# Decay exponents of four heads from 48 rows, in two matmuls on separate row halves, and a new order in the second phase

**Trace summary.** The page is one execution under the profiler, slowest core; times in us unless marked ns, Lnnn a source line. Parts: engine busy times, 40 slices in busy tenths (PEclk is TensorE's granted clock), DMA queues, the critical chain, the costliest instruction groups (busy, mean ns, idle before and its releaser), DMA issues.

```text
span 1254.3 us, 23416 instructions; the slowest of 8 cores (1246.4 to 1254.3 us)
## 1 busy us (share of the span) xinstructions
PE 1132.1 (90%) x6913; PEld 582.3 (46%) x7042; DVE 924.9 (74%) x1392; ACT 752.0 (60%) x1337; POOL 380.1 (30%) x270
## 2 busy tenths in 40 slices
PE   5887899999999999999977799999999999999886
PEld 4333444444444444444464354444444444445443
DVE  3574797878778786978774677777777777778884
ACT  3562755656555655555552567777777777777753
POOL 2321030211202020302141124444444444444644
PEclk9888999999999999999978799999999999999998
DMA  9999573738374663624335946564646565656534
GB/s 236 237 188 189 149 172 105 178 101 197 81 184 123 145 158 107 164 73 111 93 100 145 286 111 174 141 174 140 173 141 174 140 174 140 157 140 174 140 118 152
DMA packets 216191, 190.79 MB, mean 152 GB/s; under 512 B 86794, under 2 KB 190114, under 8 KB 213892
## 3 DMA queue, kind: packets, MB, share of 16 engines
q1 hardware_dynamic: 201662, 179.14, 52.5%
q0 software_dynamic: 13888, 10.00, 7.1%
q10 hardware_dynamic: 518, 0.15, 0.1%
HBM read 111.92 MB, written 70.41 MB: 145 GB/s over the span
## 4 chain that ended last, share of the span: by engine, by line
PE 51%; issue 15%; DVE 13%; ACT 10%; DMA 7%; SPq 1%; POOL 1%; DVEq 1%; ACTq 0%; another core or an unknown queue 0%; POOLq 0%
PE R L606 23%; PE R L1197 9%; PE MO L1306 6%; DVE acc L859 5%; DMA Wg<-w_in 4%; PE MO L1314 3%; ACT junkB L1421 2%; PE R L1218 2%; DMA Wst<-gmlp_ws 2%; DMA Wz<-w_in 1%; PE R L1229 1%; DVE XR L1517 1%; ACT Mt L1395 1%; DVE XR L1510 1%; PE MO L653 1%
## 5 line engine op out<-in xcount | busy, mean ns | idle before, releaser
L859 DVE SCALAR_TENSOR_TENSOR acc<-raw,cst,acc 128x512 f32<-128x512 bf16 (+1 forms) x324 | 267.7, 832 | 84.4 <-ACT raw L754 52.4
L936 POOL TENSOR_TENSOR aTr<-mx,ug 128x512 bf16<-128x512 f32 (+1 forms) x72 | 91.0, 1263 | 396.5 <-DVE mx L897 396.5
L606 PE MATMUL R<-xT,Wx 128*128 128x512 bf16 (+1 forms) x843 | 190.2, 372 | 9.1 <-ACT xhat L731 8.1
L746 ACT ACTIVATE acc<-R,cst 128x512 f32<-128x512 f32 (+1 forms) x108 | 81.0, 750 | 138.2 <-PE R L606 137.9
L1642 POOL TENSOR_TENSOR XR<-XR,nf_bc 128x1024 f32<-128x1024 f32 x34 | 79.9, 2352 | 274.0 <-ACT XR L1425 274.0
L606 PE MATMUL R<-xT,Wu 128*128 128x512 bf16 (+1 forms) x565 | 133.0, 378 | 10.2 <-DMA Wu<-w_in 9.3
L1306 PE MATMUL MO<-Wo,aT 128*128 128x512 bf16 x511 | 123.1, 383 | 15.7 <-DVE CBm L1495 10.1
L606 PE MATMUL R<-xT,Wg 128*128 128x512 bf16 (+1 forms) x566 | 131.6, 374 | 4.2 <-DMA Wg<-w_in 3.8
L1197 PE MATMUL R<-xT,Wz 128*128 128x512 bf16 (+1 forms) x573 | 125.4, 373 | 3.5 <-ACT silz L1389 3.0
L1314 PE MATMUL MO<-Wo,bT 128*128 128x512 bf16 x542 | 123.0, 379 | 1.4 <-DVE XR L1510 1.2
L606 PEld LDWEIGHTS R<-xT,Wx 128*128 128x128 bf16 x864 | 82.2, 99 | 86.2 <-issue 11.6
(11 more groups left out here) (245 smaller groups left out, 1874.5 us busy)
## 6 DMA issues: line engine op xcount, KB each, us to landing
XF<-xp SPq DMA_DIRECT2D x32, 512.0 KB, 5.2
XR<-xp SPq DMA_DIRECT2D x32, 512.0 KB, 4.5
yp<-XR SPq DMA_DIRECT2D x32, 512.0 KB, 2.7
actd<-actb SPq DMA_DIRECT2D x96, 128.0 KB, 2.2
aT<-atd SPq DMA_DIRECT2D x17, 512.0 KB, 5.6
atd<-aTr SPq DMA_DIRECT2D x64, 128.0 KB, 3.1
xTd<-xT SPq DMA_DIRECT2D x8, 1024.0 KB, 5.7
xT<-xTd SPq DMA_DIRECT2D x8, 1024.0 KB, 6.7
```

What stands on the lines that cost most here:

```text
L606: ins = nc.tensor.matmul(ring[k % 6][:, 0:T], lhsT=W[:, kk, c * 128:(c + 1) * 128], rhs=X[:, kk, 0:T], start=(kk == 0), stop=(kk == 7))
L746: nc.scalar.activation(out=acc[:, c % 3, 0:T], in_=P, func=AF.Identity, scale=cwb[:, c, 3:4], bias=cwb[:, c, 4:5])
L859: ins = nc.vector.scalar_tensor_tensor(out=A, in0=src, scalar=cwb[:, c, k:k + 1], in1=A, op0=ALU.mult, op1=ALU.add)
L936: aT_ready.inc(nc.gpsimd.tensor_tensor(out=aTr[h % 4][:, 0:T], in0=mx[:, h % 2, 0:T], in1=ug[h % 2][:, 0:T], op=ALU.mult))
```

**Timings so far.**

| what | value |
|---|---|
| times, three runs | 1255.13, 1342.42, 1358.75 us |
| the profiled execution: time, span | 1255.31 us, 1254.3 us |
| TensorE matmul busy | 1132.1 us (90%) |
| VectorE, ScalarE, GpSimd busy | 924.9, 752.0, 380.1 us |
| chain that ended last: TensorE, issue, VectorE, ScalarE, DMA | 51, 15, 13, 10, 7% |
| 760 to 1150 us: TensorE busy, ScalarE busy, granted clock | 369.44, 278.57 us of 390; 1.00 |

**Task.**

```python
a_cum = cumsum(dt * a)                       # per head, in chunks of 64
l_dec = exp(where(causal, a_cum[l] - a_cum[s], -inf))
cb    = einsum('bclgn,bcsgn->bclsg', cm, bm)
y     = einsum('bclsg,bclsge,bcsgep->bclgep', cb, l_dec, xdt) \
      + einsum('bclgn,bcgepn,bclge->bclgep', cm, h_in, exp(a_cum))
y     = rms_norm((y + xs * d_skip) * silu(z), norm_w)
out   = rms_norm(x + concat([gmlp, y]) @ w_out, norm_f_w)
```

**Modification.** The exponents of four heads come from 48 rows in place of 128: 32 rows of a mask by groups of four tokens, 8 rows and 8 rows of the two parts of the decays (a value in two pieces, times ones). The tables of two sets of four heads stand at partitions 0 to 47 and 64 to 111, and the two matmuls of a `decay` call use one each and write one bank each. `VA` and `sel` exist twice, at partitions 0 to 31 and 32 to 63, and `expo` alternates between them. `Rfl` shrinks from 2048 to 1024 columns and the zeroed buffer in HBM with it; it is loaded in four transfers instead of two, and `LG` and `VA` in six per pair of tiles instead of two. The `decay` calls move behind `out_a` and between the two `z_block`s, and `final` on ScalarE moves ahead of `rstd2`.

```diff
-RDW = 16 * (2048 + 128)
+RDW = 16 * (512 + 128)
...
-            def decay(t, g, b):
+            def decay(t, j):
                 f, r = t // 2, t % 2
...
-                pe.wait_ge(*read_Q[b])
-                D_full.inc(nc.tensor.matmul(Q[b], lhsT=LG[f % 2][:, 128 * r:128 * r + 128], rhs=Rfl[t % 2][:, 512 * g:512 * g + 512],
-                                            start=True, stop=True))
-                read_Q[b] = (L_ready, 4 * t + g + 1)
+                for b in range(2):
+                    pe.wait_ge(*read_Q[b])
+                for b in range(2):
+                    rows = slice(64 * b, 64 * b + 48)
+                    D_full.inc(nc.tensor.matmul(Q[b], lhsT=LG[f % 2][rows, j, 128 * r:128 * r + 128], rhs=Rfl[t % 2][rows, 512 * j:512 * j + 512],
+                                                start=True, stop=True))
+                    read_Q[b] = (L_ready, 4 * t + 2 * j + b + 1)
 
             def expo(t):
...
                 for b in range(2):
                     pe.wait_ge(*read_P[b])
-                    for q in range(4):
+
+                for q in range(4):
+                    for b in range(2):
                         k = 4 * b + q
-                        ins = nc.tensor.matmul(P[b][:, q * 128:(q + 1) * 128], lhsT=sel[:, k * 128:(k + 1) * 128],
-                                               rhs=VA[f % 2][:, 128 * r:128 * r + 128], start=True, stop=True)
-                    E_full.inc(ins)
-                    read_P[b] = (E_ready, 2 * t + b + 1)
+                        rows = slice(32 * b, 32 * b + 32)
+                        ins = nc.tensor.matmul(P[b][:, q * 128:(q + 1) * 128], lhsT=sel[rows, k * 128:(k + 1) * 128],
+                                               rhs=VA[f % 2][rows, 128 * r:128 * r + 128], start=True, stop=True)
+                        if q == 3:
+                            E_full.inc(ins)
+                            read_P[b] = (E_ready, 2 * t + b + 1)
...
                 if t + 1 < 34:
                     cb(t + 1, 0)
-                    decay(t + 1, 0, 1)
                 if t < 34:
                     inner(t, 0)
-                if t + 1 < 34:
-                    decay(t + 1, 1, 0)
                 if t >= 1:
                     out_a(t - 1, 0)
                 if t + 1 < 34:
-                    decay(t + 1, 2, 1)
-                    decay(t + 1, 3, 0)
+                    decay(t + 1, 0)
                 if t < 32:
                     z_block(t // 4 + 1, 2 * (t % 4))
+                if t + 1 < 34:
+                    decay(t + 1, 1)
+                if t < 32:
                     z_block(t // 4 + 1, 2 * (t % 4) + 1)
...
                 if t + 1 < 34:
                     eexp(t + 1)
+                if 2 <= t < 32:
+                    final(t - 2)
                 if 1 <= t < 35:
                     rstd2(t - 1)
...
-                if 2 <= t < 32:
-                    final(t - 2)
```

More of the change, by code:

```diff
@@ L134, in build_nc @@
         diagD = sb("diagD", (128, 8, 128), BF16)
-        sel = sb("sel", (32, D), BF16)
+        sel = sb("sel", (64, D), BF16)
+        krow = sb("krow", (8, 1024), BF16)
         RmB = sb("RmB", (64, 16), BF16)
@@ L190, in build_nc @@
         tails = sb("tails", (128, 12, 12), F32, esA)
-        zer = sb("zer", (128, 544), BF16, esA)
+        zer = sb("zer", (128, 160), BF16, esA)
         ss = sA[:, 0:8]
@@ L305, in build_nc @@
         xtok = [Wvf[:, 3072:5632].rearrange("p (r c) -> p r c", c=1280), None]
-        LG = [Wvf[:, 5632:5888], None]
-        VA = [Wvf[0:32, 5888:6144], None]
-        Rfl = [Wvf[:, 6144:8192], None]
+        LG = [v3(Wvf[:, 5632:6144], 256), None]
+        VA = [Wvf[0:64, 6144:6400], None]
+        Rfl = [Wvf[:, 6400:7424], None]
         def act_squares(m, i):
@@ L559, in dve_setup @@
             step(nc.vector.tensor_copy(out=RmB[:], in_=RmF[:]))
-            step(nc.vector.tensor_copy(out=v3(sel[:], 64), in_=RmF[0:32, :].unsqueeze(2).to_broadcast([32, 16, 64])))
+            step(nc.vector.tensor_copy(out=v3(sel[:], 64), in_=RmF[:].unsqueeze(2).to_broadcast([64, 16, 64])))
+            step(nc.vector.memset(krow[:, 512:1024], 1.0))
+            step(nc.vector.tensor_copy(out=v3(krow[0:8, 0:512], 128), in_=RmF[0:8, 0:4].unsqueeze(2).to_broadcast([8, 4, 128])))
             dve.wait_ge(ld_bc, 48)
@@ L575, in build_nc @@
         DVE_CC = DVE_ROWS + 1 + 1 + 8
-        DVE_PRO = DVE_CC + 2 + 2 + 1 + 8
+        DVE_PRO = DVE_CC + 4 + 2 + 1 + 8
         def freed(m, n):
@@ L944, in sp_ag @@
             for s in range(2):
-                dst = rd[4 * m:4 * m + n, s, :].rearrange("t (r c) -> r t c", c=2176)[:, :, 0:128]
+                dst = rd[4 * m:4 * m + n, s, :].rearrange("t (r c) -> r t c", c=640)[:, :, 0:128]
                 st_ag.inc(nc.sync.dma_start(out=dst, in_=v3(Vag[16 * s:16 * s + 16, 0:T], 128)))
@@ L981, in sp_dec @@
             tk = slice(512 * m + c0, 512 * m + c0 + 256)
-            ld_dec[s].inc(nc.sync.dma_start(out=LG[s][32:64, :], in_=agd[32:64, tk]))
-            ld_dec[s].inc(nc.sync.dma_start(out=VA[s], in_=agd[0:32, tk]))
+            if f < 2:
+                for g in range(2):
+                    ld_dec[s].inc(nc.sync.dma_start(out=LG[s][64 * g + 32:64 * g + 40, :, :], in_=v3(krow[:, 512:1024], 256)))
+            for g in range(2):
+                for q in range(2):
+                    p0 = 64 * g + 40 + 4 * q
+                    ld_dec[s].inc(nc.sync.dma_start(out=LG[s][p0:p0 + 4, :, :],
+                                                    in_=agd[32 + 16 * q:48 + 16 * q, tk].rearrange("(b g r) c -> g r b c", g=2, r=4)[g]))
+            for q in range(2):
+                ld_dec[s].inc(nc.sync.dma_start(out=VA[s][32 * q:32 * q + 32, :], in_=agd[0:32, tk]))
         def sp_half(f):
@@ L1004, in sp_rfl @@
             sp.wait_ge(st_ag, ST_AG * (t // 4 + 1))
-            for s in range(2):
-                ld_rfl[t % 2].inc(nc.sync.dma_start(out=Rfl[t % 2][16 * s:16 * s + 16, :],
-                                                    in_=rd[t, s, 0:32768].rearrange("(r c) -> r c", c=2048)))
+            if t < 2:
+                for g in range(2):
+                    for q in range(2):
+                        p0 = 64 * g + 40 + 4 * q
+                        ld_rfl[t % 2].inc(nc.sync.dma_start(out=v3(Rfl[t % 2][p0:p0 + 4, :], 512),
+                                                            in_=krow[0:4, 0:512].unsqueeze(1).to_broadcast([4, 2, 512])))
+            for g in range(2):
+                for q in range(2):
+                    p0 = 64 * g + 32 + 4 * q
+                    src = rd[t, q, :].rearrange("(b g x) -> g b x", g=2, x=2560)[g][:, 0:2048].rearrange("b (r c) -> r b c", c=512)
+                    ld_rfl[t % 2].inc(nc.sync.dma_start(out=v3(Rfl[t % 2][p0:p0 + 4, :], 512), in_=src))
         def sp_project():
@@ L1022, in sp_project @@
                         sp_h(m + 1)
-                st_zero.inc(nc.sync.dma_start(out=rd[4 * m:4 * m + n].rearrange("t s (r c) -> (t s r c)", c=2176).rearrange("(p a f) -> p a f", p=128, f=544),
-                                              in_=zer[:].unsqueeze(1).to_broadcast([128, n, 544])))
+                st_zero.inc(nc.sync.dma_start(out=rd[4 * m:4 * m + n].rearrange("t s (r c) -> (t s r c)", c=640).rearrange("(p a f) -> p a f", p=128, f=160),
+                                              in_=zer[:].unsqueeze(1).to_broadcast([128, n, 160])))
                 if m == 8:
@@ L1093, in build_nc @@
         xtok[1] = sb("xtok1", (128, 2, 1280), BF16)[:]
-        LG[1] = sb("LG1", (128, 256), BF16)[:]
-        VA[1] = sb("VA1", (32, 256), BF16)[:]
-        Rfl[1] = sb("Rfl1", (128, 2048), BF16)[:]
+        LG[1] = sb("LG1", (128, 2, 256), BF16)[:]
+        VA[1] = sb("VA1", (64, 256), BF16)[:]
+        Rfl[1] = sb("Rfl1", (128, 1024), BF16)[:]
         aT = [sb("aT%d" % i, (128, 8, 256), BF16) for i in range(2)]
@@ L1112, in build_nc @@
         SS = [xT[s // 2][:].rearrange("p k t -> p (k t)").bitcast(F32)[:, (s % 2) * 1024:(s % 2 + 1) * 1024] for s in range(4)]
-        pairs = sb("pairs", (128, 256), BF16)
-        late = sb("late", (128, 2, 128), BF16)
+        fours = sb("fours", (32, 128), BF16)
+        late = sb("late", (32, 2, 128), BF16)
         nf_bc = sb("nf_bc", (128, D), F32)
@@ L1131, in build_nc @@
         rows_set = sem("rows_set")
-        pairs_set = sem("pairs_set")
+        fours_set = sem("fours_set")
         silz_ready = sem("silz_ready")
@@ L1210, in cb @@
                 read_Q[b] = (CBm_ready, t + 1)
-            def decay(t, g, b):
+            def decay(t, j):
                 f, r = t // 2, t % 2
-                pe.wait_ge(ld_dec[f % 2], 32 * (f // 2 + 1))
-                pe.wait_ge(ld_rfl[t % 2], 32 * (t // 2 + 1))
+                pe.wait_ge(ld_dec[f % 2], 96 * (f // 2 + 1) + 32)
+                pe.wait_ge(ld_rfl[t % 2], 64 * (t // 2 + 1) + 64)
                 pe.wait_ge(rows_set, 1 if t < 32 else t - 30)
-                pe.wait_ge(*read_Q[b])
```

(34 more changed lines are left out.)

**Outcome.** Run time went up by 0.76%.

The changed kernel took 1265.62 us (1263.60 to 1266.58) against 1256.42 us before on the same chip: a ratio of 1.0076, with a 95% interval of 1.0058 to 1.0094. By the ratio it became slower by about 9.5 us. The prediction was 1243 us, from 1229 to 1256. The ratios leave out executions that are markedly longer (1342 and 1359 us before), and since in some others two cores show a granted clock near 0.95 and take some 10 us longer, the experiments are read by stages as well, as medians over the cores with a granted clock of 0.965 or more.

A forecast was written before the change was run, and what follows sets the result against it. The banks P tying TensorE to ScalarE were to bound the tile near 15.3 us: about 0.3 us a tile saved, 10 us over 33 tiles, plus some 2 us where the clock is below full, giving 1243 us (1229 to 1256).

The forecast's parts named there:

- The mechanism: In each second-phase tile, TensorE, ready at 7.6 us, idles a microsecond before expo, which waits for ScalarE's second Silu.
- its sum: Last two exponentials from 4.95 us, table load 1.28, two Silus 1.08, expo near 8.7; tile ends near 15.3 us.
- Four matmuls cost two, 0.43 us less: In each tile, four decay matmuls of about 0.22 us cost two if the row halves run at the same time.
- the 0.25 forecast: Row exponents (expo) on TensorE were to fall from 0.55 to perhaps 0.3 us a tile.
- One of the waits counted as gain: TensorE's wait of 0.34 us a tile for the mask of cb, which should go as decay moves behind out_a.
- the gain of 1.1 us for TensorE alone: From the waits, decay and expo, TensorE alone would gain about 1.1 us a tile; the end was not expected to.
- Transfers gain nothing at the end: Transfers were to bring no gain in the kernel's final time; no size was given.
- The waits for the mask and for the exponentials: TensorE's two waits in each tile, 0.34 us for the mask and 0.15 us for the exponentials, should both go.
- the final block of ScalarE: Its 3 us were mostly to fill ScalarE's 2.1 us idle ahead of rstd2, with add_b a little later, in time.
- The strongest way to slower: Row halves do not overlap; later decay pushes Silu, expo and state back 0.4 us a tile: 1268 us; slower 0.05.

**Why the prediction was wrong.**

The outcome was 1265.6 us against 1256.4 before, slower by 0.76% (ratio 1.0076, 1.0058 to 1.0094), where 1243 us and a gain had been forecast.

**The main cause: the ring between TensorE and ScalarE sets the tile, and it got longer, not shorter.** In this ring TensorE makes exponents, ScalarE takes their exponentials and then the Silus, TensorE waits for the Silus to make the row exponents, ScalarE takes those, and TensorE waits again to go on. A tile of 128 tokens took 15.80 us on the profiled core, where most had taken 15.64 and 15.3 had been forecast. Over 33 tiles the 0.5 us make 16.5 of the 22.6 us by which the forecast missed. The changed order puts the second pair of exponent matmuls behind a z projection, so the last two exponentials, the table load and the two Silus end late; and the row exponents, whose matmuls now alternate between two banks, wait for both Silus and hand over both banks only at the end. TensorE stood idle for 0.99 us there, ScalarE for 0.66 us right after. With the row exponents put back to one bank after the other, and nothing else, the 33 tiles took 518.0 us in place of 528.3 (520.4 before the change), and the kernel 1254.5 us, at 0.9996 (0.9948 to 1.0044) of the time before: the loss was gone. With the exponent matmuls moved one place earlier and the alternation kept, the 33 tiles took 516.5 us. Two different edits that shorten the same ring each give back more than the 7.9 us that the 33 tiles had lost, so the ring sets the tile. Not all of the 7.9 us is the ring's: 3.1 us fell in one tile near the start, where the granted clock was 0.87 against 0.95 before, for a reason that was not tested.

**The mechanism was forecast, its sum was not.** The prediction said that TensorE's gain would be lost waiting for the second Silu, with a microsecond idle ahead of the row exponents. That came: 0.99 us. The sum gave a tile of 15.3 us and was 0.5 us short, and the chain of the changed kernel shows where. The last two exponentials were to begin 4.95 us into the tile and began at 5.31, since each pair of exponent matmuls took 0.32 to 0.37 us and the z projection between them 1.83 in place of 1.73 us; so the row exponents, put at 8.7 us, began at 8.94. From their start to ScalarE's table load the sum had about 0.3 us, the time of the shorter row exponents; it was 0.51, since they held TensorE for 0.40 and released both banks only then. The prediction never asked which half of them lets ScalarE begin. For the second state matmul with its hand-overs the sum left about 0.48 us, and they took 0.53. The three make 0.24 + 0.21 + 0.05 us.

**"Four matmuls cost two, 0.43 us less" fell.** Two full-height matmuls had been put at 2 x 0.22 us. A pair from 48 rows took 0.32 to 0.37 us, and eight full-height matmuls that followed such rows took 1.83 us, where eight behind full-height ones took 1.73. So a pair costs 0.42 to 0.47 us with what it adds behind it, and the gain is about zero. The row exponents did gain, 0.40 us against 0.55, if less than the 0.25 forecast: eight matmuls behind them took 1.83 us before the change as well as after, as 32-row matmuls stood ahead of them in both. The Trainium skill, in "TensorE: Matmul & The Clock Gate", Part 3, gives 3.07x for four 32-row matmuls packed together. This case's trace, which packs two, agrees in kind: the two of a pair overlap, 0.32 us against 0.44 for two in turn, but 0.1 us of that is lost behind them.

**One of the waits counted as gain was partly work.** The prediction took 0.34 us ahead of the output projection for a wait for the mask. Of the four exponent matmuls of each tile the trace before has records of only three (75 matmuls beside 100 weight loads from 760 to 1150 us), and the weight load of the fourth, at 922.77 us, lies in that gap. So about 0.2 of the 0.34 us was this matmul, which the gain of 1.1 us for TensorE alone, about the sum of 0.34, 0.15, 0.43 and 0.25, counts a second time. The forecast time does not rest on it.

**"Transfers gain nothing at the end" left out what they cost.** At the seam between the two phases SyncE issued sixteen loads where it had issued four for the first tile's tables, ahead of a store that ScalarE, VectorE and GpSimd wait for; the stretch from the first z projection to the first output projection grew from 42.6 to 49.0 us. With the six loads of constant rows put behind that store it took 45.1 us and the kernel 1260.1 us, at 1.0040 (1.0009 to 1.0071); no run separates the other 2.5 us. The issue of each of these 8 KB loads took 0.65 to 0.81 us, and it was on the path. The Trainium skill, in "DMA: Bandwidth & Descriptors", "Issuing engines are not separate DMA queues", calls the sequencer's time to initiate a DMA "usually small relative to the DMA itself"; no trace here has the landing of these loads, so no run tests that comparison. In the other direction, TensorE came to the second phase 4.9 us earlier. With the old size of the zero stores put back it came there about 2 us later again, and the kernel's time showed no difference; what the other 3 us are, and whether any of it is more than the spread from one execution to the next, was not settled.

**What held.** The waits for the mask and for the exponentials ahead of the z projection went. Moving the final block of ScalarE, which normalizes the output, made no difference to the changed kernel's tile: with it put back the 33 tiles took 528.2 us. In the kernel before it seems to have set the pace: the one tile at full clock whose exponentials had no such block ahead of them took 15.05 us. The strongest way to slower named in the prediction, row halves that do not overlap, with Silu and state pushed back by 0.4 us a tile, is half of what happened in kind: the halves overlap, but the gain goes in the matmuls behind them. That its 1268 us lie near the outcome is luck, since the tiles lost about 0.15 us each and the rest came from the seam and from the tile at the lower clock. The outcome lies within 2% of the time before, which had been given 0.83, but with the other sign.

**What to carry to other kernels.**

When two engines hand banks to each other in a ring, sum the ring, with the latency of each waited-for instruction, and ask for every hand-over what the first piece waits for and when the first piece is released; interleaving two banks gives up the head start of the first. Work saved on an engine that then waits is worth nothing, and the place of a call can undo what the call saves. Count the transfers added ahead of a barrier by their issue time on the queue, however small they are.

**What the runs showed of the hardware.**

A pair of 48-row, 512-column matmuls on separate row halves took 0.32 us on the chain (0.37 where ScalarE waited for it), against 0.22 us for one full-height matmul. Eight full-height matmuls behind such a pair took 1.83 us, and so did eight behind 32-row matmuls, before the change too; behind full-height ones eight took 1.73. Eight 32-row, 128-column matmuls took 0.40 us alternating between two row groups and 0.55 one after the other. At the seam of the changed kernel the issue of a small load by SyncE took 0.32 to 0.48 us from HBM rows and 0.65 to 0.81 us from the constant rows in SBUF, and the issue of one transposing load 5.67 us before and 6.31 after (5.00 with the constant rows behind the store), all ahead of the store that ended the phase. Eight 512-column `out_a` matmuls took 3.62 us in the stretch with a granted clock of 0.87, and 1.89 us at 1.00. With the calls in the order of the change, a tile's 0.3 us hung on whether ScalarE's table load began 0.17 or 0.66 us behind its last Silu.
